# Banded attention: an output share of a turn ahead of the products with probabilities; the fourth norm's inverse behind three of its four centring operations

### Which function is being tuned?

```python
def _swa(x, w_q, sinks, w_o, k_band, v_band, rel_bias):
    q = (x @ w_q).reshape(B, nb, BLOCK, SWA_KV_HEADS, G, SWA_HEAD_DIM)
    s = jnp.einsum('bnqkgd,bnjkd->bnkgqj', q, k_band) * SWA_HEAD_DIM ** -0.5
    ...
    m = jnp.maximum(s.max(-1), sink)
    p = jnp.exp(s - m[..., None])
    denom = p.sum(-1) + jnp.exp(sink - m)
    p = (p / denom[..., None])
    o = jnp.einsum('bnkgqj,bnjkd->bnqkgd', p, v_band).reshape(B, S, SWA_Q_HEADS * SWA_HEAD_DIM)
    return o @ w_o

def _layernorm(x, g, b):
    mu = xf.mean(-1, keepdims=True)
    var = jnp.square(xf - mu).mean(-1, keepdims=True)
    return (xf - mu) * lax.rsqrt(var + LN_EPS) * g + b
```

### What does the change do?

In the written order of a turn, `w` now stands ahead of `o` in turns 2 to 5 too, as it did already in turns 6 to 8. The lists of `q` and `w`, and of the results, keep their order, so the stream of weights and the banks are the same. In the fourth layer norm, three of the four centring operations come ahead of `inverse` and the fourth behind the increment of `rinv`; the wait for the fourth's end now stands there too.

```diff
@@ -153,7 +153,7 @@
 for _p in range(10):
     _turn = [("s", _p)] * (_p < 8) + [("t", _h) for _h in (2 * _p - 2, 2 * _p - 1) if 0 <= _h < 16]
     _share = [("w", _p - 2)] * (2 <= _p)
-    _turn += [("q", _p + 2), *[("o", _p - 1)] * (1 <= _p), *_share] if _p < 6 else [*_share, *[("o", _p - 1)] * (_p < 9)]
+    _turn += [*[("q", _p + 2)] * (_p < 6), *_share, *[("o", _p - 1)] * (1 <= _p < 9)]
     SWA_TURNS.append(_turn)
@@ -2126,7 +2126,7 @@
-            def inverse(name, centred, logarithm=False):
+            def inverse(name, centred, logarithm=False, behind=None):
@@ -2141,6 +2141,8 @@
                 last.then_inc(sig("rinv"), 1)
+                if behind:
+                    behind()
                 dve.wait_ge(sig("rstd"), n + 1)
@@ -2407,11 +2409,14 @@
-            for t in range(2):
-                for d in range(2):
-                    last = stt(tok(x, t, d), tok(rest, t, d), column("mean", t), tok(gb, 0, d), ALU.subtract, ALU.mult)
-            own.link(last)
-            inverse("ln3", True)
+            def centred(q):
+
+                t, d = divmod(q, 2)
+                return stt(tok(x, t, d), tok(rest, t, d), column("mean", t), tok(gb, 0, d), ALU.subtract, ALU.mult)
+
+            for q in range(3):
+                centred(q)
+            inverse("ln3", True, behind=lambda: own.link(centred(3)))
```

### What did one profiled run look like?

One profiled execution on the slowest core, in us unless ns is written; L12 is line 12 of the kernel. 1 busy time (PEld: TensorE's weight loads), 2 busy tenths in 40 slices (PEclk: granted clock), 3 DMA queues, 4 the chain that ended last, 5 costly groups with the idle time before them and its releaser, 6 DMA issues.

```text
span 1073.1 us, 21320 instructions
## 1 busy us (share of the span) xinstructions
PE 1063.8 (99%) x7745; PEld 931.8 (87%) x7745; DVE 781.5 (73%) x1370; ACT 642.5 (60%) x1160; POOL 15.0 (1%) x29
## 2 busy tenths in 40 slices
PE   9999999999999999999999999999999999999998
PEld 7978888888887788888888988898999979999997
DVE  5877766667896676666687888656764968877776
ACT  5876555544676765445568974445567357666663
POOL 1000000000000000000010000000000000000000
PEclk9999999999999999999999999999999999999999
DMA  8636555555665346555564543122255645656662
GB/s 323 248 133 216 190 184 194 195 184 170 213 216 155 103 156 197 189 182 181 190 221 135 175 136 103 49 76 76 80 177 176 180 155 178 196 180 191 183 190 97
DMA packets 49170, 181.75 MB, mean 169 GB/s; under 512 B 5537, under 2 KB 5697, under 8 KB 48209
## 3 DMA queue, kind: packets, MB, share of 16 engines
q1 hardware_dynamic: 46800, 170.41, 48.8%
q0 software_dynamic: 1584, 7.63, 2.4%
q10 hardware_dynamic: 720, 2.79, 0.7%
HBM read 179.74 MB, written 1.07 MB: 168 GB/s over the span
## 4 chain that ended last, share of the span: by engine, by line
PE 86%; DVE 8%; ACT 3%; issue 1%; DMA 1%; ACTq 0%; DVEq 0%
PE acc L774 25%; PE work L717 8%; PE work L701 7%; PE work L704 7%; PE work L705 7%; PE work L720 4%; PE acc L701 4%; PE acc L705 3%; PE acc L704 3%; DVE wlo L2093 3%; ACT whi L1472 2%; PE work L722 1%; PE work L757 1%; DMA sqr<-x_t 1%; PE work L926 1%
## 5 line engine op out<-in xcount | busy, mean ns | idle before, releaser
L2093 DVE TENSOR_TENSOR wlo<-raw,whi 128x1024 fp32r<-128x1024 f32 x317 | 382.5, 1223 | 87.1 <-ACT whi L1472 85.2
L1472 ACT ACTIVATE whi<-raw 128x1024 fp32r<-128x1024 f32 x319 | 335.4, 1058 | 50.1 <-PE work L701 18.9
L701 PE MATMUL work<-xhl,whi 128*128 128x256 f32 x544 | 154.4, 284 | 0.9 <-ACT k_ L1818 0.2
L704 PE MATMUL work<-xhl,whi 128*128 128x256 f32 x544 | 152.7, 281 | 0.0
L705 PE MATMUL work<-xhl,wlo 128*128 128x256 f32 x544 | 152.7, 281 | 0.0
L717 PE MATMUL work<-xhl,whi 128*128 128x512 f32 x420 | 148.9, 393 | 0.0
L720 PE MATMUL work<-xhl,wlo 128*128 128x256 f32 x480 | 124.7, 280 | 0.0
L774 PE MATMUL acc<-whi,hh 128*128 128x512 f32 x344 | 109.6, 396 | 0.7 <-DVE hl L2108 0.7
L774 PE MATMUL acc<-whi,hl 128*128 128x512 f32 x344 | 109.0, 395 | 0.0
L774 PE MATMUL acc<-wlo,hh 128*128 128x512 f32 x344 | 108.9, 395 | 0.0
L701 PEld LDWEIGHTS work<-xhl,whi 128*128 128x128 f32 x544 | 102.5, 188 | 5.4 <-DVE sm L2272 1.6
(11 more groups left out here) (464 smaller groups left out, 1900.5 us busy)
## 6 DMA issues: line engine op xcount, KB each, us to landing
raw<-weights SPq DMA_DIRECT2D x319, 512.0 KB, 3.7
gb<-ln_rows POOLq DMA_DIRECT2D x4, 1024.0 KB, 6.7
memraw<-mem_t SPq DMA_DIRECT2D x1, 1024.0 KB, 7.2
x<-mem_tok SPq DMA_DIRECT2D x1, 1024.0 KB, 5.8
x<-x_tok ACTq DMA_DIRECT2D x1, 1024.0 KB, 6.6
qlat<-bias_scratch POOLq DMA_DIRECT2D x1, 1024.0 KB, 11.1
qlat<-bias_scratch POOLq DMA_DIRECT2D x4, 256.0 KB, 4.3
out_tok<-res SPq DMA_DIRECT2D x4, 256.0 KB, 2.1
```

What stands on the lines that cost most here:

```text
L701: a = mm(dst, whi[:, n % RING, col], hi, start=start, stop=False, skip_group_check=shared)
L704: mm(dst, whi[:, n % RING, col], lo, start=False, stop=False, skip_group_check=shared)
L1472: act_fn(whi[:, n % RING, :], raw[:, n % RING, :], ACT.Copy).then_inc(cut_hi, 1)
L2093: tt(wlo[:, n % RING, :], raw[:, n % RING, :], whi[:, n % RING, :].bitcast(F32), ALU.subtract).then_inc(cut_lo, 1)
```

### How long did it take before?

| | us |
|---|---|
| median of three runs (lowest, highest) | 1075.1 (1074.71, 1075.28) |
| the profiled execution | 1074.92 |
| its span, from the first to the last instruction | 1073.1 |
| TensorE matmul busy | 1063.8 (99%) |
| VectorE busy | 781.5 (73%) |
| ScalarE busy | 642.5 (60%) |

### What was predicted before the run?

TensorE, busy for 99% of the span at full clock, was taken to bound the kernel. New waiting 4.9, tail 0.2, changes of work -0.5 and norm -0.3 gave +4.3 us: 1079.4 us, range 1077.9 to 1081.5.

### What happened to the run time?

The changed kernel takes **1078.72 us** as the median of seven runs (1078.55 to 1080.92); the kernel before, run beside it, takes 1074.71 (1074.44 to 1075.48). The profiled execution took 1078.91 us with a span of 1077.1, against 1074.92 and 1073.1 before. The lines of the kernel behind L2143 have moved: L2272, L2285, L2288, L2412, L2417 and L2171 of before are now L2274, L2287, L2290, L2415, L2422 and L2173.

What follows compares the result with a forecast made beforehand.

Steps and rivals of the forecast that it cites:

- The cover goes: Turns 3 to 5: without `w` behind `o`, late scores make `q` start 3.45 us behind `s`; 4.9 us of new waiting.
- The tail: Turns 6 to 8: scores of turn 6 come 1.57 us late, mostly absorbed by VectorE's idle time; 0.2 us reaches turn 8.
- Changes of work: TensorE from last `q` matmul to next `s`: new order makes a turn 0.12 us shorter, four times; -0.5 us.
- The fourth norm: Fourth layer norm: fourth centring runs beside ScalarE's root, VectorE's next operation starts sooner; -0.3 us, bounds 0 and -0.4.
- No new wait: Rival, turns 3 to 5: VectorE cuts `w` beside the share, scores 0.96 us behind `s` decide; -0.8 us, 1074.3; chance 0.09.
- The heavier tail: Rival, turns 6 to 8: all 1.6 us of lateness go through to turn 8; +5.7, 1080.8 us; chance 0.08.
- The clock: Rival, turns 3 to 5: waits drop TensorE's clock to 1.2 GHz; 26 us added, some 1105 us; chance 0.02.

Runs made afterwards that it cites:

- cuts_first: Changed kernel with ScalarE and VectorE both taking the cut of `w` ahead of `o`, in the written order; 1074.22 us, -0.8 us against the kernel before.
- norm_alone: Changed kernel with the old order of the turns put back, so only the fourth norm is new; 1074.61 us, ratio 0.9996 to the kernel before.
- cuts_to_6: Changed kernel with the cut of `w` ahead of `o` on ScalarE and VectorE up to turn 6, behind from turn 7; 1073.36 us.
- after_again: The changed kernel once more, unedited; 1078.69 us, +3.9 us against the kernel before.
- act_first: Changed kernel with only ScalarE taking its cut of `w` ahead of `o`, VectorE as it was; 1077.22 us, +2.2 us against the kernel before.
- turns_alone: Kernel before with only the new order of the turns, its fourth norm unchanged; 1079.46 us, +4.4 us against the kernel before.
- cut_twice: Changed kernel with VectorE's cut of the share `w` done twice in turns 2 to 5, same values; 1087.03 us, +12.3 us against the kernel before.
- q_ahead: Changed kernel with `q` right behind `s`, ahead of the transposes, and ScalarE's cut and the results' list to match; 1075.36 us, ratio 1.0001 to before.

### Why was the prediction right?

It named the place and the mechanism, and the size within 0.3 us: +4.3 forecast, +4.0 measured. The tail and the fourth norm came about otherwise than it said. By its steps:

**The cover goes: right, to 0.02 us.** The scores were put at 2.63 us behind `s` and `q` at 3.45; measured 2.63 and 3.44. The 4.9 us of new waiting, 1.67 + 1.57 + 1.67, came as 1.66 + 1.57 + 1.67. It could be so close because the earlier trace rows already held the pattern at the one place where nobody paid for it. `cuts_first` shows the cause as the prediction had it: the sort in `shares_last`, not the new order on TensorE.

**The tail: right in size, but by other waits.** 0.2 was taken, 0.13 measured: of the 1.57 us by which the scores of turn 6 are late, 0.17 is left at the scores of turn 7, which start 2.80 us behind `s`. But the waits ahead of the transposes of turn 8, 0.40 and 0.55 before, did not stay as forecast. Of the changed kernel, turns 7 and 8:

```profile
365.65 0.55 PE L926 MATMUL work<-con,pr 128*128 128x128 f32 x3 [0.37 <-DVE ol L2108]
...
369.76 0.52 PE L926 MATMUL work<-con,sc 128*128 128x128 f32 x3
...
370.83 0.52 PE L926 MATMUL work<-con,pr 128*128 128x128 f32 x3 [0.55 <-DVE pr L2290]
```

The second transposes of turn 7 now wait 0.37 us for the late remainder of turn 6, which reads the bank that they need. In turn 8 the first transposes show no wait any more and the second the same 0.55. The prediction did not name the wait in turn 7.

**Changes of work: the term that was mis-sized.** -0.5 was taken, and it is -0.8. The step from `q` to `w` is 0.12 us (324.61 to 324.73), as taken. But the earlier trace rows gave 2.97 us from `w` to `o` in a turn without `q`, where the first pair of `w` follows a transpose; behind `q` it is 2.88 to 2.90, since that pair takes 0.46 us until the next one starts, as inside the share, and not 0.55. From the last matmul of `q` to the next `s` it is 3.81 us in place of 4.02, four times. With the terms as measured the sum is 4.9 + 0.1 - 0.8 - 0.4 (the norm, below) = +3.8, against 4.0 in the times. Of the 0.7 us by which the time came out below the number given, 0.4 is the kernel before, with a median of 1074.71 beside the changed one and 1075.1 when the number was made; the other 0.3 is the size of this term's error.

**The fourth norm: right in size, and lost again in one execution.** From the first centring to the final scaling 0.3 us less was taken; it went from 3.61 us to 3.23 in the profiled execution and 3.22 in `norm_alone`, 0.4 less. Yet in the profiled execution TensorE waited 0.71 us for the norm, not the 0.3 forecast. VectorE's line L2125, ScalarE's cut, GpSimd's remainder and TensorE's wait in it:

```profile
562.03 1.06 ACT L1472 ACTIVATE whi<-raw 128x1024 fp32r<-128x1024 f32 x1 [0.77 <-DMA raw<-weights]
...
563.24 2.42 POOL L635 TENSOR_TENSOR wlo<-raw,whi 128x1024 fp32r<-128x1024 f32 x1 [9.24 <-ACT whi L1472]
...
564.99 0.68 DVE L2125 TENSOR_TENSOR stat<-stat 128x2 f32<-128x2 f32 x1
566.11 2.08 DVE L2415 SCALAR_TENSOR_TENSOR x<-res,stat,gb 128x512 f32<-128x512 f32 x3
...
569.34 2.74 DVE L2422 SCALAR_TENSOR_TENSOR x<-x,stat,gb 128x512 f32<-128x512 f32 x4
...
574.51 1.31 PE L799 MATMUL acc<-con,res 128*128 128x128 f32 x10 [0.71 <-DVE res L2173]
```

A slot of weights landed late, ScalarE's cut waited 0.77 us for it, and GpSimd's remainder of that slot ran until 565.66. VectorE's operation on 128x2 values, ahead of the centring, ended with it and took 0.68 us in place of 0.16. In the second profile of the changed kernel GpSimd's subtraction ended earlier, 0.13 us into that operation, which took its usual 0.16, and TensorE's wait was 0.18 us; in `cuts_to_6` it was 0.17, much as in `norm_alone`. Of `after_again`:

```profile
562.64 2.41 POOL L635 TENSOR_TENSOR wlo<-raw,whi 128x1024 fp32r<-128x1024 f32 x1 [8.71 <-ACT whi L1472]
...
564.92 0.16 DVE L2125 TENSOR_TENSOR stat<-stat 128x2 f32<-128x2 f32 x1
...
573.90 1.31 PE L799 MATMUL acc<-con,res 128*128 128x128 f32 x10 [0.18 <-DVE res L2173]
```

**The rivals.** *No new wait* fell, and `cuts_first` shows that it was only one condition away: with the cut ahead of `o` on both engines the scores start 0.96 us behind `s`, which is the point the rival named. That the time is -0.8, the number it gave, is partly luck: turns 2 to 5 take 0.8 us less (33.82 in place of 34.65), the norm some 0.4 less, and from the `s` of turn 7 to the product behind the attention 0.5 is lost. *The heavier tail* fell with the 0.13. *The clock* was wrong in size: it was put at the whole of three turns, 26 us. Nor does the profiled execution show it: its clock is at the upper level throughout. A lower mean clock shows in 3 of the 12 executions of the changed kernel, with about 2 us more (below).

### What carries over to other kernels?

When the order of one engine's work is changed, follow the engines that read its results too: an item that was hidden beside the last thing the first engine did must move with it, or it comes to stand ahead of the read that frees the next bank. The time at which a bank comes free is set by everything that its reader does first, so look for the reader's idle time one item earlier and put the deferrable work there. The pattern that the new order makes may already stand somewhere in the old trace, at a place where nobody pays for it; priced there, it carried over to a few hundredths of a microsecond here.

### What did the runs show of the hardware that was not expected?

**With waits of under two microseconds, some executions show a lower mean clock.** No execution of the kernel before (55 runs), nor of `norm_alone`, `cuts_first` and `cuts_to_6` (33 runs, whose profiles show no wait of TensorE's matmuls over 0.2 us for the scores), had a mean granted clock below 0.999; nor had any of the 11 of `act_first`, with three waits of 1.10 us. With three waits of 1.71 us (the changed kernel twice, and `turns_alone`) 4 of 17 had 0.998, and those of the changed kernel took 1080.41, 1080.92 and 1080.77 us where the others took about 1078.7: some 2 us more, the size of one fall in `cut_twice`. `q_ahead`, with waits of 0.73 and 1.41 us, had 0.998 in 3 of 11. With waits of 2.97 us all 4 executions lay between 0.995 and 0.998. The Trainium skill ("TensorE: Matmul & The Clock Gate", section "A second HAM failure mode: psum-queue depth-cycling") tells of a kernel that cycles through PSUM banks and whose clock goes back and forth because TensorE idles between groups of matmuls; `cut_twice`, whose granted clock goes from 1.00 to 0.50, back to 1.00 and then to 0.55, agrees. Where in the turns the clock fell in the three slower runs of the changed kernel is not shown, as none of them was the profiled one; that it is one of the three waits is argued from the counts, and eleven runs without a fall are too few to tell 1.10 us from 1.71.

**A tiny operation on VectorE ended together with GpSimd's.** L2125 takes 0.16 us in the fourth norm of the kernel before. In the third norm, behind the banded attention, it took 0.39 or 0.40 us in every profile here; in that of before from 374.78 to 375.18, beside a GpSimd subtraction that ended at 375.16 (372.75 + 2.41). In the fourth norm it took 0.68 in the changed kernel, as above, and 0.42 and 0.29 in `cuts_first` and `act_first`. Each time it ended within 0.03 us of GpSimd's. VectorE's operations of 128x512 (L2121), which read one input from PSUM, kept their 0.68 to 0.69 us beside the same subtraction. The Trainium skill ("SBUF — State Buffer", section "SBUF: two separate sides") describes an SBUF port pair that VectorE and GpSimd share as a lock, held for a whole instruction, by a VectorE operation with two SBUF inputs against a GpSimd one that reads SBUF. The ends of L2125 agree with that. No run here moved the subtraction on purpose, so the cause is argued, and what is shown is that the two end together.
